# Three large weight slots instead of six small ones in the last stages of a hybrid decoder step

**Profiler page.** The page is one execution under the profiler, slowest core; times in us unless marked ns, Lnnn a source line. Parts: engine busy times, 40 slices in busy tenths (PEclk is TensorE's granted clock), DMA queues, the critical chain, the costliest instruction groups (busy, mean ns, idle before and its releaser), DMA issues.

```text
span 1398.1 us, 22930 instructions; the slowest of 8 cores (1384.5 to 1398.1 us)
## 1 busy us (share of the span) xinstructions
PE 1302.0 (93%) x9397; PEld 1253.0 (90%) x9397; DVE 690.5 (49%) x1387; ACT 449.3 (32%) x1030; POOL 194.7 (14%) x159
## 2 busy tenths in 40 slices
PE   4889999999999999989999999999997999989998
PEld 4778888888889898989999999999996889989997
DVE  3456565656565656552356666766765141131101
ACT  5442424233333324232233443344345110112101
POOL 4132121203030303020021111211110000000000
PEclk9999999999999999999999999999998999989999
DMA  7110301021101210143522223123215628968992
GB/s 184 43 48 17 90 7 43 0 76 33 47 2 47 62 46 3 39 131 91 168 61 66 71 65 95 31 65 95 55 43 161 219 94 279 289 182 250 286 289 94
DMA packets 153386, 138.78 MB, mean 99 GB/s; under 512 B 6930, under 2 KB 149595, under 8 KB 153141
## 3 DMA queue, kind: packets, MB, share of 16 engines
q1 hardware_dynamic: 153284, 137.32, 34.0%
HBM read 133.21 MB, written 4.16 MB: 98 GB/s over the span
## 4 chain that ended last, share of the span: by engine, by line
PE 79%; DVE 9%; ACT 4%; DMA 4%; issue 2%; POOL 1%; SPq 0%; DVEq 0%; ACTq 0%; POOLq 0%
PE psum L839 11%; PE psum L646 10%; PE psum L474 9%; PE psum L476 9%; PE psum L475 9%; PE psum L913 4%; PE psum L636 3%; PE psum L494 3%; PE psum L509 2%; PE psum L751 2%; DVE arena L1354 2%; PE psum L720 2%; PE psum L757 1%; DMA slab<-in_w_in 1%; PE psum L662 1%
## 5 line engine op out<-in xcount | busy, mean ns | idle before, releaser
L474 PE MATMUL psum<-xh,wh 128*128 128x346 f32 x960 | 327.8, 341 | 6.2 <-POOL wl L1855 3.8
L476 PE MATMUL psum<-xh,wl 128*128 128x346 f32 x960 | 311.2, 324 | 0.0
L475 PE MATMUL psum<-xl,wh 128*128 128x346 f32 x960 | 311.1, 324 | 0.0
L1354 DVE SCALAR_TENSOR_TENSOR arena<-psum,ct,arena 128x342 f32<-128x342 f32 (+2 forms) x408 | 222.1, 546 | 164.8 <-ACT arena L1000 153.7
L474 PEld LDWEIGHTS psum<-xh,wh 128*128 128x128 f32 x960 | 184.1, 192 | 7.6 <-POOL wl L1855 4.1
L475 PEld LDWEIGHTS psum<-xl,wh 128*128 128x128 f32 x960 | 184.0, 192 | 0.4
L476 PEld LDWEIGHTS psum<-xh,wl 128*128 128x128 f32 x960 | 183.4, 191 | 0.0
L1855 POOL TENSOR_TENSOR wl<-slab,wh 128x1024 fp32r<-128x1024 f32 x40 | 95.2, 2380 | 596.3 <-ACT wh L984 596.3
L977 ACT ACTIVATE arena<-psum 128x512 f32<-128x512 f32 (+6 forms) x198 | 89.8, 467 | 248.6 <-PE psum L636 80.2
L1543 DVE TENSOR_TENSOR arena<-arena,psum 128x512 f32<-128x512 f32 x144 | 99.2, 689 | 95.0 <-PE psum L646 95.0
L646 PE MATMUL psum<-arena 128*128 128x128 f32 x1152 | 139.8, 278 | 0.0
(11 more groups left out here) (354 smaller groups left out, 1605.8 us busy)
## 6 DMA issues: line engine op xcount, KB each, us to landing
pair<-in_w_in SPq DMA_DIRECT2D x28, 1024.0 KB, 5.9
slab<-in_w_in SPq DMA_DIRECT2D x40, 512.0 KB, 4.1
pair<-in_w_ff_up SPq DMA_DIRECT2D x16, 1024.0 KB, 6.6
pair<-in_w_ff_down SPq DMA_DIRECT2D x16, 1024.0 KB, 8.6
pair<-in_w_ssm_up SPq DMA_DIRECT2D x8, 1024.0 KB, 7.0
arena<-in_x_rows SPq DMA_DIRECT2D x2, 2048.0 KB, 14.4
arena<-d_gc SPq DMA_DIRECT2D x8, 512.0 KB, 5.9
pair<-in_w_mk SPq DMA_DIRECT2D x4, 1024.0 KB, 14.2
```

What stands on the lines that cost most here:

```text
L474: pe.matmul(out, w_hi, x_hi, start=(k == 0), stop=False)
L475: pe.matmul(out, w_hi, x_lo, start=False, stop=False)
L476: mm = pe.matmul(out, w_lo, x_hi, start=False, stop=(k == KT - 1))
L1354: ins = dve.scalar_tensor_tensor(out=dst, in0=bk[:, at_ - HALO + r:at_ - HALO + r + w], scalar=ctv[:, t, 3 + r:4 + r], in1=dst, op0=ALU.mu ...
```

**Timings so far.**

| | before |
|---|---|
| median of 3 timed runs | 1400.38 us (1398.96 to 1401.55) |
| the profiled execution, span of the slowest core | 1398.1 us |
| spans of the 8 cores | 1384.5 to 1398.1 us |
| PE, DVE, ACT, POOL busy | 93%, 49%, 32%, 14% |
| DMA, mean over the span | 99 GB/s, 138.78 MB |
| loads of `w_ff_up` / `w_ff_down`, 1 MB each, issue to landing | 6.6 / 8.6 us (median) |

**Task.**

```python
k, v = rmsnorm(mem) @ w_mk, rmsnorm(mem) @ w_mv                       # mk, mv: 1024 x 1024
merged = sigmoid(gate_a) * (o_a @ w_gdn_up) \
       + sigmoid(gate_b) * (y_b @ w_ssm_up)                           # gu: 1024 x 1024, su: 2048 x 1024
x = x + merged @ w_out                                                # wo: 1024 x 1024
x = x + cross_attn(rmsnorm(x), k, v, w_cq, w_co)                      # cq, co: 1024 x 1024
hf = rmsnorm(x) @ w_ff_up                                             # fu: 1024 x 4096
x = x + square(relu(hf)) @ w_ff_down                                  # fd: 4096 x 1024
```

**Modification.** From the memory keys on, a load brings 8 x 128 x 512 values (2 MB, rows of 2 KB) into one of three slots: the first is the two old slots in a row, the other two lie over `xh`. A unit of two tiles reads half of a load (`half_of`), and a slot is free again when the second unit that reads it has ended. The last product works on four tiles at once, in four PSUM banks, where it had two. `pair_ready` and `load_pair` remain for the stages before.

```diff
-        RING = 6
-        pair_slots += [overlay(f"pair{i}", "xh", (i - 2) * PAIR, PAIR) for i in range(2, RING)]
+        pairs = sb("pairs", 2 * PAIR)[:, :]
+        WIDE = 3
+        widev = [t.rearrange("p (k c) -> p k c", k=KT) for t in
+                 [pairs] + [overlay(f"wide{i}", "xh", (i - 1) * 2 * PAIR, 2 * PAIR) for i in range(1, WIDE)]]
...
+        def w_wide(name, j, r0=0):
+            return rows_of(name, r0)[:, :, j * 4 * P:(j + 1) * 4 * P]
+
+        FK, SK = FF // P // KT, ST_N // KT
         later = []
         for name, w in (("mk", "w_mk"), ("mv", "w_mv"), ("gu", "w_gdn_up")):
-            later += [(f"{name}{j}", w_pair(rows_of(w), j * 2 * P), f"{name}{j}") for j in range(KT // 2)]
-        for j in range(KT // 2):
-            later += [(f"su{j}_{s}", w_pair(rows_of("w_ssm_up", s * KT), j * 2 * P), f"su{j}") for s in range(ST_N // KT)]
+            later += [(f"{name}.{j}", w_wide(w, j), f"{name}{2 * j + 1}") for j in range(KT // 4)]
+        later += [(f"su.{j}_{s}", w_wide("w_ssm_up", j, s * KT), f"su{2 * j + 1}") for j in range(KT // 4) for s in range(SK)]
...
+        later += [(f"fu.{j}", w_wide("w_ff_up", j), f"fu{2 * j + 1}") for j in range(FF // P // 4)]
+        later += [(f"fd.{j}_{s}", w_wide("w_ff_down", j, s * KT), j * FK + s + 1) for j in range(KT // 4) for s in range(FK)]
+        wide_place = {n: (i % WIDE, i // WIDE, later[i - WIDE][2] if i >= WIDE else None) for i, (n, _, _) in enumerate(later)}
...
+            def wide_ready(name):
+                slot, n, _ = wide_place[name]
+                pe.wait_ge(wide_loaded[slot], 16 * (n + 1))
+                return widev[slot]
+
+            def half_of(name, j):
+                return wide_ready(name)[:, :, j % 2 * 2 * P:(j % 2 + 1) * 2 * P]
...
-            def products(unit, pairs, src, ready=None):
-                ws = [pair_ready(p) for p in pairs]
+            def products(unit, j, wides, src, ready=None):
+                ws = [half_of(n, j) for n in wides]
...
             for j in range(KT // 2):
-                products(f"su{j}", [f"su{j}_{s}" for s in range(ST_N // KT)], lambda k: ybv[:, k, :])
+                products(f"su{j}", j, [f"su.{j // 2}_{s}" for s in range(SK)], lambda k: ybv[:, k, :])
...
-            for j in range(KT // 2):
-                two = [banks.use(f"fd{j}_{e}", "scan") for e in "ab"]
+            for j in range(KT // 4):
+                tiles = [banks.use(f"fd{2 * j + q}_{e}", "scan") for q in range(2) for e in "ab"]
...
+            def load_wide(name):
+                slot, _, before = wide_place[name]
+                if before is None:
+                    if slot == 0:
+                        look(sp, f"C{SG_N - 1}")
+                        look(sp, f"zb{SG_N - 1}")
+                elif isinstance(before, str):
+                    look(sp, before)
+                elif before % FK == 0:
+                    look(sp, f"fd{2 * (before // FK) - 1}_b")
+                else:
+                    sp.wait_ge(down_parts, before // FK * (FK - 1) + before % FK)
+                sp.dma_start(widev[slot], wide_at[name]).then_inc(wide_loaded[slot], 16)
```

More of the change, by code:

```diff
@@ L162, in hybrid_step @@
         PAIR = KT * 2 * P
-        pair_slots = [sb(f"pair{i}", PAIR)[:, :] for i in range(2)]
-        RING = 6
+        pairs = sb("pairs", 2 * PAIR)[:, :]
+        pairv = [pairs[:, i * PAIR:(i + 1) * PAIR].rearrange("p (k c) -> p k c", k=KT) for i in range(2)]
+        WIDE = 3
         assert 4 * PAIR <= KT * NX
-        pair_slots += [overlay(f"pair{i}", "xh", (i - 2) * PAIR, PAIR) for i in range(2, RING)]
-        pairv = [s.rearrange("p (k c) -> p k c", k=KT) for s in pair_slots]
+        widev = [t.rearrange("p (k c) -> p k c", k=KT) for t in
+                 [pairs] + [overlay(f"wide{i}", "xh", (i - 1) * 2 * PAIR, 2 * PAIR) for i in range(1, WIDE)]]
         AR = 17412
@@ L300, in hybrid_step @@
         whi_ready, wlo_ready = sem("whi_ready"), sem("wlo_ready")
-        pair_loaded = [sem(f"pair_loaded{i}") for i in range(RING)]
+        pair_loaded = [sem(f"pair_loaded{i}") for i in range(2)]
+        wide_loaded = [sem(f"wide_loaded{i}") for i in range(WIDE)]
         y0_ready, tanh_ready, mixed = sem("y0_ready"), sem("tanh_ready"), sem("mixed")
@@ L374, in rows_of @@
             return io[name][0][r0 * P:(r0 + KT) * P, :].rearrange("(k p) c -> p k c", p=P)
+        def w_wide(name, j, r0=0):
+            return rows_of(name, r0)[:, :, j * 4 * P:(j + 1) * 4 * P]
+        FK, SK = FF // P // KT, ST_N // KT
         later = []
         for name, w in (("mk", "w_mk"), ("mv", "w_mv"), ("gu", "w_gdn_up")):
-            later += [(f"{name}{j}", w_pair(rows_of(w), j * 2 * P), f"{name}{j}") for j in range(KT // 2)]
-        for j in range(KT // 2):
-            later += [(f"su{j}_{s}", w_pair(rows_of("w_ssm_up", s * KT), j * 2 * P), f"su{j}") for s in range(ST_N // KT)]
+            later += [(f"{name}.{j}", w_wide(w, j), f"{name}{2 * j + 1}") for j in range(KT // 4)]
+        later += [(f"su.{j}_{s}", w_wide("w_ssm_up", j, s * KT), f"su{2 * j + 1}") for j in range(KT // 4) for s in range(SK)]
         for name, w in (("wo", "w_out"), ("cq", "w_cq"), ("co", "w_co")):
-            later += [(f"{name}{j}", w_pair(rows_of(w), j * 2 * P), f"{name}{j}") for j in range(KT // 2)]
-        later += [(f"fu{j}", w_pair(rows_of("w_ff_up"), j * 2 * P), f"fu{j}") for j in range(FF // P // 2)]
-        FK = FF // P // KT
-        for j in range(KT // 2):
-            later += [(f"fd{j}_{s}", w_pair(rows_of("w_ff_down", s * KT), j * 2 * P), f"fd{j}_{s}") for s in range(FK)]
-        PAIRS += [(n, src, i % RING, unit) for i, (n, src, unit) in enumerate(later)]
-        pair_place, slot_uses, frees = {}, [0] * RING, {}
+            later += [(f"{name}.{j}", w_wide(w, j), f"{name}{2 * j + 1}") for j in range(KT // 4)]
+        later += [(f"fu.{j}", w_wide("w_ff_up", j), f"fu{2 * j + 1}") for j in range(FF // P // 4)]
+        later += [(f"fd.{j}_{s}", w_wide("w_ff_down", j, s * KT), j * FK + s + 1) for j in range(KT // 4) for s in range(FK)]
+        wide_place = {n: (i % WIDE, i // WIDE, later[i - WIDE][2] if i >= WIDE else None) for i, (n, _, _) in enumerate(later)}
+        wide_at = {n: src for n, src, _ in later}
+        pair_place, slot_uses, frees = {}, [0] * 2, {}
         for n, _, slot, unit in PAIRS:
@@ L749, in memory_keys @@
             def memory_keys(j):
-                w = pair_ready(f"mk{j}")
+                w = half_of(f"mk.{j // 2}", j)
                 hand(f"mk{j}", lambda bk: (pe.matmul(bk[:, i * M_N:(i + 1) * M_N], w[:, k, i * P:(i + 1) * P], mn[:, k, :],
@@ L755, in memory_values @@
             def memory_values(j):
-                w = pair_ready(f"mv{j}")
+                w = half_of(f"mv.{j // 2}", j)
                 hand(f"mv{j}", lambda bk: (pe.matmul(bk[:, t * M_N:(t + 1) * M_N], mn[:, k, t * P:(t + 1) * P], w[:, k, :],
@@ L844, in _ @@
             for j in range(KT // 2):
-                products(f"gu{j}", [f"gu{j}"], lambda k: oav[:, k, :])
+                products(f"gu{j}", j, [f"gu.{j // 2}"], lambda k: oav[:, k, :])
             for j in range(KT // 2):
-                products(f"su{j}", [f"su{j}_{s}" for s in range(ST_N // KT)], lambda k: ybv[:, k, :])
+                products(f"su{j}", j, [f"su.{j // 2}_{s}" for s in range(SK)], lambda k: ybv[:, k, :])
             for j in range(KT // 2):
-                products(f"wo{j}", [f"wo{j}"], lambda k: mg[:, k, :],
+                products(f"wo{j}", j, [f"wo.{j // 2}"], lambda k: mg[:, k, :],
                          (lambda k: pe.wait_ge(merged, k // 2 + 1)) if j == 0 else None)
@@ L861, in behind_norm @@
                 for j in range(width):
-                    products(f"{name}{j}", [f"{name}{j}"], lambda k: xg[:, k, :],
+                    products(f"{name}{j}", j, [f"{name}.{j // 2}"], lambda k: xg[:, k, :],
                              (lambda k: pe.wait_ge(xg_ready, n * KT + k + 1)) if j == 0 else None)
@@ L898, in _ @@
             for j in range(KT // 2):
-                products(f"co{j}", [f"co{j}"], lambda k: at[:, k, :])
+                products(f"co{j}", j, [f"co.{j // 2}"], lambda k: at[:, k, :])
             behind_norm("fu", 1, FF // P // 2)
-            for j in range(KT // 2):
-                two = [banks.use(f"fd{j}_{e}", "scan") for e in "ab"]
-                for b, n in two:
+            for j in range(KT // 4):
+                tiles = [banks.use(f"fd{2 * j + q}_{e}", "scan") for q in range(2) for e in "ab"]
+                for b, n in tiles:
                     pe.wait_ge(bank_taken[b], n)
                 for s in range(FK):
-                    w = pair_ready(f"fd{j}_{s}")
-                    for i, (b, _) in enumerate(two):
+                    w = wide_ready(f"fd.{j}_{s}")
+                    for i, (b, _) in enumerate(tiles):
                         for k in range(KT):
@@ L916, in _ @@
                             mm.then_inc(bank_full[b], 1)
-                        elif i == 1:
```

(24 more changed lines are left out.)

**After the run.** The edit cost 1.4% of the run time.

The kernel takes 1420.65 us (1420.61 to 1421.66) where the kernel before takes 1400.97 us in the same series: 19.7 us more, a ratio of 1.0141 (95% interval 1.0126 to 1.0157). The direction was forecast, the size was not: 1412 us, range 1407 to 1418.

What follows compares the result with a forecast made beforehand. TensorE was taken to set the end, with no weight wait to remove, so coarser slots could only add: 1400.4 + 8.3 + 1.3 + 1.2 + 1 = 1412 us, range 1407 to 1418.

Steps and rivals of the forecast that it cites:

- the up and down products: Up and down products: a load has 14.3 us to land in, against a median of 8.4 us; no stall, no gain.
- stall ahead of su2: State-space product: su.1_1 is issued only when su1 ends, so TensorE waits a whole 2 MB load, about 8.3 us.
- stall ahead of su0: Start of state-space product: su.0_1, issued when gu1 ends behind 2 MB of cache loads, comes about 1.3 us late.
- stall ahead of wo2: Output product behind su3: wo.1, issued when su3 ends and needed 7.2 us later, comes about 1.2 us late.
- lower clock: TensorE: the idle stretch may cost granted clock, about 1 us.
- 1 us until the first bytes: Load su.1_1: about 1 us before data, then 7.1 to 7.6 us for 2.1 MB, within the 8.3 us stall.
- The strongest way to the other side: 2 KB rows land faster, stall shrinks to some 4 us, earlier starts give as much back: 1399 us; faster 0.03.

**Why the direction was right and the size wrong.**

The main cause is that three slots of 2 MB, each released late and waited for as a whole, leave too little in flight. The state-space product runs in four units, su0 to su3, and each pair of units reads two loads: su0 and su1 the first two, su2 and su3 the next two, su.1_0 and su.1_1. The first two loads hold two of the three slots until su1 has ended, so su.1_1 is issued only then, and TensorE stands still until it has landed.

The prediction had this mechanism: nothing in the chain before waits for weights, so that there is nothing to win, and TensorE stands still ahead of su2 for a whole load of 2 MB. The trace after shows it: su1 ends, 0.03 us later the load is issued, and su2 starts 10.60 us after the end of su1 on the slowest core. A run shows that this is the cause: with that one load moved to a fourth slot and nothing else changed the kernel took 1405.8 to 1410.1 us (median 1408.5) instead of 1420.65 us, and no core stood still ahead of su2. With rows of 1 KB again and the slots and waits left coarse it took 1422.7 us (a single execution) and the stall was 8.2 to 11.7 us, so the length of the rows has no part in it that shows. With loads cut in half and each half waited for by itself, the slots still three, it took 1406.3 to 1410.0 us; with four slots of 2 MB in a ring 1404.1 to 1406.0 us; with six slots of 1 MB that are only released by twos 1400.0 to 1406.6 us. A fourth slot in the ring thus takes away 15 or more of the 19.7 us, and no run shows what the 4 to 5 us that stay are made of.

It was also right that the up and down products neither gain nor lose (57.19 us for the down product, 57.20 us before; 144.6 us from the start of co, the output product of the cross attention, to the end on average, 144.9 us before).

The step that failed is the sizing of the terms: the sum put 11.8 us on top of the kernel before, and every term was too small. The prices of a restart of TensorE and of a load's way from issue to landing were off. The measured values are means over the eight cores, from the start of gu (the product ahead of su0) to the start of co, rounded one by one; wo2 is the third unit of the output product behind su3:

| term | forecast us | measured us |
|---|---|---|
| stall ahead of su2 | 8.3 | 9.5 (8.3 to 11.4) |
| stall ahead of su0 | 1.3 | 3.3 (0.9 to 4.4) |
| stall ahead of wo2 | 1.2 | 2.3 (0.9 to 3.1) |
| lower clock (what is left) | 1 | 4.0 |
| sum | 11.8 | 19.2 |

**The clock** is the largest miss. The prediction took one charge of 1 us for one idle stretch. There are three stalls. Behind the one ahead of su2 TensorE ran slower on all eight cores and lost about 2.0 us, behind the one ahead of su0 on six cores and 1.5 us in the mean of all eight, behind the one ahead of wo2 on four cores and 0.9 us in the mean; elsewhere the stretch was 0.4 us shorter. On the slowest core the granted clock was 0.70 in the long stall and 0.88 in the 16.4 us behind it; 128 instructions took 16.44 us there and 14.53 us ahead of it. Behind the stalls of 3.5 to 4.4 us ahead of su0 the first sixteen instructions took 3.2 to 3.8 us on six of the eight cores, against 1.95 us at full clock. Stalls of 0.9 to 2.5 us in this execution were followed by full speed, those of 2.6 us and more were not; with the fourth slot it also followed stalls of 2.3 and 2.4 us, so the runs give no sharp limit. Behind a short stall the clock falls only when the engine is at work again, as two stretches of core 0 show, the stall ahead of wo2 and the time behind it (from and to, length; busy us of PE, PEld, DVE, ACT, POOL with their instructions; granted clock, share of the DMA engines, GB/s):

```profile
1214.80:1217.60 2.80, 0.05 (x1) 0.00 (x0) 0.43 (x1) 1.10 (x4) 0.00 (x0) 1.00 1.05 404
1217.60:1227.00 9.40, 9.39 (x69) 9.40 (x70) 0.73 (x2) 1.10 (x4) 0.00 (x0) 0.82 1.02 375
```

A matmul of this product takes 275 ns at 2.4 GHz, and 552 to 583 ns are seen behind a stall, which is the level of 1.2 GHz. By the Trainium skill ("TensorE: Matmul & The Clock Gate", What's actually happening) the low rate is the default and activity releases it; the trace agrees, as the granted clock is 0.70 in the long stall and the first sixteen instructions behind it take 3.78 us before the rate comes back. So a stall of TensorE is to be priced with its restart: here 15.2 us of stalls cost 19.2. The kernel before had a row for that price. These are its first 128 instructions behind its own gap, of gu (duration ns min/median/max, first and last start):

```profile
L839 PE MATMUL psum<-oa,pair x128: 272/275/583, 1157.0 to 1172.7; 128*128 128x129 f32 x128
```

They take 15.7 us, where half of the state-space product, 128 instructions too, takes 14.3 us: 1.4 us for one restart, and about 4 us for three.

**The time of one load** is the other. The prediction had 1 us until the first bytes, for which it had no row, and all of the rate for the one load. The DMA's timeline of core 0 of the kernel after (busy share of the DMA engines in tenths, and GB/s), 24 us in 40 slices of 0.6 us from 1180 us on, covers its stall (su.1_1 issued at 1183.48, su2 started at 1191.7 us):

```profile
DMA  0100000628999999999999999999999999997000
GB/s 0 27 0 0 0 0 0 38 61 328 375 410 396 369 393 304 314 403 454 369 416 403 416 403 382 389 386 363 346 351 346 351 345 350 289 165 126 12 0 0
```

There is a trickle of 38 and 61 GB/s from 1184.2 us on, and the flow sets in near 1185.4 us, 1.9 us after the issue and not 1. From there it runs at 304 to 454 GB/s, faster than the 277 to 293 GB/s that the forecast took; but the load does not have this to itself, since the stores of the keys and values, the next load and a first store of the states are issued within 2 us: 291 GB/s over 8.3 us are 2.42 MB, of which the load is 2.10. Two errors of opposite sign left 8.3 us nearly right for this core (8.25). When the stores and the next load were held back until su.1_1 had landed, the mean stall was 8.5 us in place of 9.5, and the kernel took 1419.36 us. For the stalls ahead of su0 and wo2 the same error counts in full: these loads are issued 7.15 us before they are needed, so that with mean stalls of 3.3 and 2.3 us they took about 10.5 and 9.5 us to land, not the 8.4 to 8.5 us behind the forecast. Even in the steady down product a load of 2 MB takes 8.9 to 9.0 us from issue to landing (median).

**The slowest core** has a stall that is longer than the mean. Of the cores 0 and 1, 2 and 3, 4 and 5, 6 and 7, the one that comes to su2 later always stood still longer: 8.25 and 10.04, 8.48 and 10.60, 8.41 and 10.71, 8.28 and 11.38 us. It is so for all eight pairs of the two runs with the loads cut in half as well. On the slowest core part of it is a late start of the flow, which passes 280 GB/s only 3.5 us after the issue (at 1192.72 us), in 40 slices of 0.3 us from 1192 us on:

```profile
GB/s 0 0 0 0 0 0 41 55 7 14 41 96 102 123 287 348 348 403 403 403 396 430 410 403 396 423 403 375 403 376 430 417 362 396 355 205 259 266 389 416
```

The early core's long burst of loads and stores follows its own stall, just when the late one waits, as far as the two records' clocks can be laid over each other. By the Trainium skill ("HBM Reference", Specifications (TRN2)) two cores share the bandwidth of their memory; the pattern here, the later core 1.8 to 3.1 us longer, is in line with it and does not prove it. No run took the partner's traffic away, so how much of the 2 to 3 us is its doing stays open; with a core's own other traffic held back three pairs lay within 0.9 us of each other, but the pair with the slowest core kept 8.07 and 10.18 us.

The strongest way to the other side, that longer rows land so much faster that the stall nearly goes and starts before it win something, did not happen: the stall was 9.5 us and not some 4. The long rows do run faster (up to 410 GB/s, below), but nothing before waited for them.

**What to carry to other kernels.**

A ring of slots is judged by the bytes that may be in flight while one unit runs, and not by its size: a unit that needs two large loads at once and frees both at its end leaves only one of three slots to fetch into, and the engine then waits for a full load, issue to landing. Look for the unit with the most inputs, and write down for it when each of its slots came free. When a slot must be large, cut its load and let the consumer wait for the part that it reads (the kernel then took 1408.6 us instead of 1420.65, with no more memory), and price every stall of TensorE with the slow matmuls behind it, from a row of the kernel itself.

**What the runs showed of the hardware.**

Rows of 2 KB do flow faster than rows of 1 KB. These are the bursts of the steady down product: 40 slices of 1.45 us from 1329 us of the kernel before (core 0), and 40 of 1.425 us from 1350 us of the kernel after (core 3):

```profile
GB/s 280 309 307 268 304 279 296 295 268 295 258 289 297 302 296 292 302 295 270 278 286 314 295 285 275 305 375 345 331 112 2 0 0 0 0 11 0 0 0 0
```

```profile
GB/s 325 105 338 407 401 233 103 303 407 405 257 69 343 404 404 257 52 279 410 404 326 73 315 402 410 310 181 384 408 394 91 0 0 0 0 11 0 0 0 0
```

With short rows the flow is nearly even and in no slice above 375 GB/s; with long ones it swings between 52 and 410 GB/s with the slots. The slots differ too between these two, but the run with the changed slots and rows of 1 KB has its highest slice at 377 GB/s (core 6, 40 slices of 1.425 us from 1346 us), where the same core with rows of 2 KB reaches 410:

```profile
GB/s 245 301 377 301 300 169 291 311 274 336 236 298 344 315 294 202 249 323 286 335 278 292 320 318 300 183 6 0 0 11 0 0 0 0 0 0 0 0 0 0
```

The averages of the kernels before and after are close (280 and 291 GB/s over 45 us of this product), because TensorE takes 294 GB/s and no more. A faster transfer is worth nothing where TensorE sets the pace.
